# Homes of the buffers in the partition: the split weights, the rounded inputs and most of the gated tiles on one side of the middle

**Trace summary.** How to read it: one execution, slowest core, us unless ns; L and a number is a source line. 1 busy time by engine, 2 the same in 40 slices (tenths; PEclk the granted TensorE clock), 3 DMA queues, 4 the chain that set the end, 5 groups by cost and what they waited for, 6 DMA issues and landing times.

```text
span 857.5 us, 9558 instructions; the slowest of 8 cores (850.3 to 857.5 us)
## 1 busy us (share of the span) xinstructions
PE 815.1 (95%) x3583; PEld 648.9 (76%) x3583; DVE 560.8 (65%) x698; ACT 468.3 (55%) x636; POOL 7.9 (1%) x23
## 2 busy tenths in 40 slices
PE   6999999999999999979999898999999998979995
PEld 5888888888888888858888796888778886656663
DVE  4574444444442222248479678999899998688886
ACT  5452222222222322235555658887888778778765
POOL 0000000000000000010000001000000000000000
PEclk9999999999999999989999999999999999989997
DMA  7523222222224332322557969999999999999991
GB/s 204 173 83 114 94 93 92 93 97 96 98 86 134 93 92 86 99 81 92 145 176 222 283 188 323 320 337 319 330 331 328 330 329 328 325 332 320 339 318 49
DMA packets 50798, 170.94 MB, mean 199 GB/s; under 512 B 5432, under 2 KB 8760, under 8 KB 50752
## 3 DMA queue, kind: packets, MB, share of 16 engines
q1 hardware_dynamic: 50752, 170.33, 61.9%
HBM read 170.05 MB, written 0.26 MB: 199 GB/s over the span
## 4 chain that ended last, share of the span: by engine, by line
PE 84%; DVE 6%; ACT 4%; DMA 4%; issue 1%; DVEq 0%; SPq 0%; ACTq 0%
PE ps L1587 77%; DVE w_lo L1073 2%; DMA deep_mix<-stream 2%; PE ps L1593 2%; ACT w_hi L671 1%; DMA raw<-stream 1%; PE ps L1882 1%; DVE tail_lo L1073 1%; PE ps L1711 1%; PE ps L1900 1%; PE ps L1700 1%; DVE xt L1396 1%; DMA raw<-gate_up 0%; ACT b_p L995 0%; PE ps L1622 0%
## 5 line engine op out<-in xcount | busy, mean ns | idle before, releaser
L1073 DVE TENSOR_TENSOR w_lo<-raw,w_hi 128x1024 fp32r<-128x1024 f32 (+1 forms) x114 | 135.2, 1204 | 86.0 <-ACT w_hi L671 85.5
L1587 PE MATMUL ps<-x_hi,w_hi 128*128 128x512 f32 x392 | 154.1, 393 | 7.6 <-DVE x_lo L1100 7.5
L671 ACT ACTIVATE w_hi<-raw 128x1024 fp32r<-128x1024 f32 (+1 forms) x114 | 115.8, 1038 | 81.3 <-PE ps L1587 73.5
L1587 PE MATMUL ps<-x_hi,w_lo 128*128 128x512 f32 x392 | 153.5, 391 | 0.0
L1587 PE MATMUL ps<-x_lo,w_hi 128*128 128x512 f32 x392 | 153.5, 391 | 0.0
L1587 PEld LDWEIGHTS ps<-x_hi,w_hi 128*128 128x128 f32 x392 | 74.3, 189 | 23.7 <-issue 8.4
L1587 PEld LDWEIGHTS ps<-x_lo,w_hi 128*128 128x128 f32 x392 | 74.1, 189 | 15.5
L1587 PEld LDWEIGHTS ps<-x_hi,w_lo 128*128 128x128 f32 x392 | 74.2, 189 | 15.4
L1587 PE MATMUL ps<-w_hi,xs_hi 128*128 128x512 f32 (+1 forms) x180 | 73.3, 407 | 5.9 <-DVE xs_lo L1436 3.1
L1587 PE MATMUL ps<-w_lo,xs_hi 128*128 128x512 f32 (+1 forms) x180 | 71.1, 395 | 0.0
L1587 PE MATMUL ps<-w_hi,xs_lo 128*128 128x512 f32 (+1 forms) x180 | 71.1, 395 | 0.0
(11 more groups left out here) (282 smaller groups left out, 1462.7 us busy)
## 6 DMA issues: line engine op xcount, KB each, us to landing
raw<-stream SPq DMA_DIRECT2D x69, 512.0 KB, 11.9
deep_mix<-stream SPq DMA_DIRECT2D x54, 512.0 KB, 18.8
raw<-gate_up SPq DMA_DIRECT2D x41, 512.0 KB, 4.1
deep_x<-stream SPq DMA_DIRECT2D x36, 512.0 KB, 18.2
deep_x_hi<-stream SPq DMA_DIRECT2D x36, 512.0 KB, 18.7
deep_x_lo<-stream SPq DMA_DIRECT2D x36, 512.0 KB, 18.6
spare<-stream SPq DMA_DIRECT2D x18, 512.0 KB, 18.4
raw<-down SPq DMA_DIRECT2D x16, 512.0 KB, 3.9
```

What stands on the lines that cost most here:

```text
L671: act.activation(hi[:, at, cols], src[:, cols], ACT.Copy).then_inc(hi_split, 1)
L1073: dve.tensor_tensor(lo[:, at, cols], src[:, cols], hi[:, at, cols].bitcast(F32), ALU.subtract).then_inc(lo_split, 1)
L1587: ins = pe.matmul(dst, lhs, rhs, start=start and n == 0, stop=stop and n == 2)
```

**Starting point.**

| | before |
|---|---|
| time, median of 3 | 859.28 us |
| profiled execution | 859.2 us, span 857.5 us |
| TensorE matmuls busy | 815.1 us (95%), 3583 |
| TensorE weight loads busy | 648.9 us (76%) |
| VectorE busy | 560.8 us (65%) |
| ScalarE busy | 468.3 us (55%) |
| moved by DMA | 170.94 MB, mean 199 GB/s |

**Task.**

```python
def rmsnorm(x, g):
    return x * lax.rsqrt(jnp.mean(x * x, axis=-1, keepdims=True) + EPS) * g

def swiglu(h, w_gate, w_up, w_down):            # 1024 -> 2816 -> 1024
    return (jax.nn.silu(h @ w_gate) * (h @ w_up)) @ w_down

def reference(x, norm_g, ffn_w_gate, ffn_w_up, ffn_w_down, a_w_in, ...):   # x: 1 x 512 x 1024, float32
    for i in range(2):
        g = norm_g[i]
        x = x + 0.5 * rmsnorm(swiglu(rmsnorm(x, g[0]), ...first FFN of layer i...), g[1])
        # layer 0: mLSTM matrix memory; layer 1: attention over a window of 128 with sinks
        x = x + rmsnorm(mixer(rmsnorm(x, g[2]), ...), g[3])
        x = x + 0.5 * rmsnorm(swiglu(rmsnorm(x, g[4]), ...second FFN...), g[5])
    return x
```

**Modification.** Nothing that is computed, waited for or transferred changes; only the order in which the buffers are allocated, and so their byte offsets in a partition. Offsets in KB, counted from the allocations:

| buffers | before | after |
|---|---|---|
| `w_hi`, `w_lo` | 64-96 | 0-32 |
| `x_hi`, `x_lo` (and `y_ffn`, `deep_x_hi`, `deep_x_lo`) | 16-48 | 32-64 |
| region: `h_hi` | 118-162 | 64-108 |
| region: `h_lo` | 162-206 | 108-152 |
| in the region: `xs_hi`, `xs_lo` | 118-126 | 64-72 |
| in the region: `hs`, `at`, `tail` | above 118 | 72-108 |
| in the region: `xt`, `gains`, `deep_mix`, `m_k`, `m_e`, `x_whole` | above 118 | 108-152 |
| `x` (and `deep_x`), `raw` | 0-16, 48-64 | 152-184 |

```diff
@@ -206,11 +206,8 @@
-        with ExitStack() as own:
-            x = sb("x", [P, KT, T], F32, own)
-        with ExitStack() as own:
-            deep_x = sb("deep_x", [P, RING, UNIT], F32, own)
-        ctx.enter_context(nc.sbuf_tensor("x_room", [P, KT, T], F32))
+        w_hi = sb("w_hi", [P, RING, UNIT], F32R)
+        w_lo = sb("w_lo", [P, RING, UNIT], F32R)
         with ExitStack() as own:
             x_hi = sb("x_hi", [P, KT, T], F32R, own)
...
@@ -224,9 +221,61 @@
+        with ExitStack() as own:
+            h_hi = sb("h_hi", [P, FT, T], F32R, own)
+            h_lo = sb("h_lo", [P, FT, T], F32R, own)
+        with ExitStack() as own:
+            xs_hi = sb("xs_hi", [P, KT, TQ], F32R, own)
+            xs_lo = sb("xs_lo", [P, KT, TQ], F32R, own)
...
+            with ExitStack() as mix:
+                with ExitStack() as use:
+                    h_tok = sb("h_tok", [P, 2, WIDE], F32, use)
+                    hs_hi = sb("hs_hi", [P, 2, WIDE // P, TQ], F32R, use)
+                    hs_lo = sb("hs_lo", [P, 2, WIDE // P, TQ], F32R, use)
...
+                at_hi = sb("at_hi", [P, KT, TQ], F32R, mix)
+                at_lo = sb("at_lo", [P, KT, TQ], F32R, mix)
+                tail_hi = sb("tail_hi", [P, TAIL - RING, UNIT], F32R, mix)
+                tail_lo = sb("tail_lo", [P, TAIL - RING, UNIT], F32R, mix)
+            own.enter_context(nc.sbuf_tensor("near_room", [P, 9, D], F32))
+            xt = sb("xt", [P, D], F32, own)
+            gains = sb("gains", [P, 2, D], F32, own)
...
+            with ExitStack() as mix:
+                deep_mix = sb("deep_mix", [P, 6, UNIT], F32, mix)
...
+        ctx.enter_context(nc.sbuf_tensor("region", [P, 2 * FT, T], F32))
+
+        with ExitStack() as own:
+            x = sb("x", [P, KT, T], F32, own)
+        with ExitStack() as own:
+            deep_x = sb("deep_x", [P, RING, UNIT], F32, own)
+        ctx.enter_context(nc.sbuf_tensor("x_room", [P, KT, T], F32))
         raw = sb("raw", [P, RING, UNIT])
-        w_hi = sb("w_hi", [P, RING, UNIT], F32R)
-        w_lo = sb("w_lo", [P, RING, UNIT], F32R)
...
@@ -255,51 +304,6 @@
-        with ExitStack() as own:
-            h_hi = sb("h_hi", [P, FT, T], F32R, own)
-            h_lo = sb("h_lo", [P, FT, T], F32R, own)
...
-        ctx.enter_context(nc.sbuf_tensor("region", [P, 2 * FT, T], F32))
```

More of the change, by code:

```diff
@@ L225, in build @@
         ctx.enter_context(nc.sbuf_tensor("x_lo_room", [P, KT, T], F32))
+        with ExitStack() as own:
[5 more added lines that the diff above has]
+            with ExitStack() as mix:
+                m_v = sb("m_v", [P, TT, HEADS, DV1], F32, mix)
+                m_o = sb("m_o", [P, HEADS, DV], F32, mix)
+                og = sb("og", [P, HEADS, DV], F32, mix)
+                m_sc = sb("m_sc", [P, 2, TT, TQ], F32, mix)
+                m_q = sb("m_q", [P, KT // 2, TQ], F32, mix)
+                m_max = sb("m_max", [P, TQ], F32, mix)
+                m_max_hi = sb("m_max_hi", [P, TQ], F32R, mix)
+                m_max_lo = sb("m_max_lo", [P, TQ], F32R, mix)
+                pads = sb("pads", [HEADS, 2, T], F32, mix)
+            with ExitStack() as mix:
[3 more added lines that the diff above has]
+                    hs_lo = sb("hs_lo", [P, 2, WIDE // P, TQ], F32R, use)
+                with ExitStack() as use:
+                    q_tok = sb("q_tok", [P, D], F32, use)
+                    b_p = sb("b_p", [P, 8, P], F32, use)
+                    b_pt = sb("b_pt", [P, 8, P], F32, use)
+                mix.enter_context(nc.sbuf_tensor("use_room", [P, 3, D], F32))
+                at_hi = sb("at_hi", [P, KT, TQ], F32R, mix)
[5 more added lines that the diff above has]
+            gains = sb("gains", [P, 2, D], F32, own)
+            with ExitStack() as mix:
+                m_k = [sb(f"m_k{par}", [P, KT // 2, T], F32, mix) for par in range(2)]
+                m_e = sb("m_e", [P, TT, HEADS, TQ], F32, mix)
+            with ExitStack() as mix:
+                deep_mix = sb("deep_mix", [P, 6, UNIT], F32, mix)
+                with ExitStack() as use:
+                    kv_tok = sb("kv_tok", [P, 2 * P], F32, use)
+                    b_q = sb("b_q", [P, KT, CHUNK], F32, use)
+                    b_k = [[sb(f"b_k{g}{par}", [P, TQ], F32, use) for par in range(2)] for g in range(KV)]
+                with ExitStack() as use:
+                    fold = [sb(f"fold{j}", [P, WIDE], F32, use) for j in range(2)]
+                mix.enter_context(nc.sbuf_tensor("fold_room", [P, 2 * P + KT * CHUNK + 2 * KV * TQ], F32))
+                x_whole = sb("x_whole", [P, KT - WHOLE_K, TQ], F32, mix)
+                mask_hi = sb("mask_hi", [P, TQ], F32R, mix)
```

**Outcome.** New time over old: 0.993, so faster.

The changed kernel takes 851.69 us (851.11 to 852.86, four runs); the kernel before, measured once more beside it, takes 857.97 us (856.27 to 859.75, four runs). The ratio is 0.993 with a 95% interval of 0.991 to 0.995: 6.0 us less, between 4.3 and 7.7. Now and then an execution of any of these kernels comes out some per cent longer, with a lower granted clock on one half of the cores; such slow executions are left out of all times and ratios here. The profiled execution of the changed kernel took 851.11 us, its span 849.4 us.

The account below looks back on a forecast made before the run. TensorE was taken to bound the kernel up to about 540 us, then the full DMA stream with TensorE nearly full. 859.3 - 2.6 (h) - 1.3 (w with xs) - 0.4 (later) = 855.0 us, range 851.8 to 858.2.

Parts of the forecast that it names:

- TensorE sets the pace up to about 540 us: Whole kernel up to about 540 us: matmuls follow one another without idle time in the long stretches; afterwards DMA is full.
- a pair of operands on two sides of the middle: TensorE matmuls: operands on opposite sides of a partition middle, between 96 and 118 KB, cost about 7 ns more.
- those which read `h_hi` gain and `h_lo`'s mostly don't: 528 matmuls over the gated tiles: two thirds get both operands on one side, saving some 365 x 7 ns = 2.6 us.
- w with xs ahead of 560 us: Some 185 matmuls of w with xs in 440 to 560 us, on the path: 1.3 us saved.
- a tenth of 3.8 us: After 560 us: some 550 matmuls of w with xs, hs and at gain 3.8 us; stream-limited, so 0.4 us counted.
- the way to 861 us: Nearly full VectorE or ScalarE stretches: slowdown from raw and x lying across, or contention, cancels TensorE's gain; no separate chance given.

**Why the prediction was right in the direction and wrong in the reason.**

The main cause: TensorE steps from one matmul of 512 columns to the next in 226.7 ns when the home of the weights it loads and the home of what it streams differ by a multiple of 256 bytes, and in 233.3 ns when they differ by 32 bytes beyond that. In the kernel before the region with the gated tiles, xs, hs and tail started 32 bytes off against the split weights `w_hi` and `w_lo`; the new order happened to bring it to remainder 0. The kernel before with nothing but 32 unused bytes ahead of the region took 0.9946 of the old time (0.9928 to 0.9963), the whole change 0.993 (0.991 to 0.995), and the changed kernel with the region pushed 32 bytes off took 0.999 (0.997 to 1.0011). So the change did not gain by what it was made for.

- **That TensorE sets the pace up to about 540 us, and every nanosecond of a matmul there counts.** Right, and it goes on setting it to about 712 us (below). From the first to the last matmul over h the eight cores took 123.0 us before and 119.5 us after.
- **That a pair of operands on two sides of the middle costs 7 ns more than a pair on one side.** This is the step that failed. The size was right, 6.6 ns by the starts, and the reason was wrong: the rows compared pairs that differed in the side and in the remainder at once. With the homes as before and 32 bytes of padding the matmuls over h took 389 ns instead of 396; with the new homes and 32 bytes the other way they took 395. What should have warned: `tail_hi` with `xs_hi`, on one side, took 394 ns before, and not the 389 of x with w.
- **That of the matmuls over h those which read `h_hi` gain and `h_lo`'s mostly don't, 365 x 7 ns = 2.6 us.** Two thirds of 528 are 352, a small slip. Undersized, by the same wrong reason. `h_lo` was not brought to the side of the weights, and its matmuls fell to 389 ns as well: 528 x 6.6 ns = 3.5 us, which is the 3.5 us that the trace shows.
- **That w with xs ahead of 560 us gives 1.3 us, and all that comes after it a tenth of 3.8 us, because the stream is the limit.** This is the second step that failed. Together 1.7 us were forecast; with only the later buffers pushed 32 bytes off, the changed kernel took 0.9966 of the old time instead of 0.993, so they are worth about 3.1 us, with intervals of 1.3 and 1.7 us on the two ratios. (Behind 560 us the trace has 643 such matmuls and not 550; at a tenth that changes nothing.) The DMA engines were full, 332 GB/s at 540 to 560 us in both kernels, but from 505 to 719 us no compute engine of any core stood idle for a transfer, so TensorE and not the stream was the limit. The FFN from about 515 to 613 us gained, 100.4 to 98.2 us, of which 1.5 us is the step at like granted clock. The next FFN gained only 98.2 to 97.8 us, because the granted clock fell to half at its start on all eight cores of the changed kernel, and on one of eight before. Without that fall this FFN took 97.9 to 98.2 us with steps of 233 ns and 96.4 us, on the one core that shows it, with steps of 228 ns. From there to the end nothing was gained (135.8 and 135.9 us); what holds that stretch was not separated.
- **That VectorE and ScalarE don't slow down when raw and x lie across from w (the way to 861 us).** Right. The split of a unit from raw into tail takes 1221 ns before and after, and VectorE's busy time is 559.8 us after and 560.8 us before.

The forecast was 4.3 us less, 855.0 us. Measured were 851.69 us beside 857.97 us of the kernel before, 6.0 us less by the ratio, with 4.3 us at the edge of its interval. Taken by itself 851.69 us lies 0.1 us below the range of 851.8 to 858.2 us; the ratio applied to the 859.28 us known when it was made gives 853.3 us, inside it. The forecast lies near the result partly by luck: its price of 7 ns came from the right rows under the wrong name, and two terms were too small, one because `h_lo` gained too, one because the stream was taken for the limit where it wasn't.

**What to carry to other kernels.**

Before explaining a difference of some nanoseconds between matmuls of one shape by where buffers lie, write down the start address of both operands as built, and their difference modulo 256 bytes. A padding of 32 bytes is the cheapest experiment on any allocation order, and here it was worth as much as a new order of all the large buffers: put small tiles of odd size behind the large operands of TensorE, or pad after them. A DMA share of 1.00 does not make the stream the limit: look whether a compute engine stands idle for a transfer. And when a stage gains less than its matmuls do, compare cores by how often the granted clock fell in it before blaming something else.

**What the runs showed of the hardware that was not expected.**

- The step depends on two addresses of the same engine together, that of the weights it loads and that of what it streams. The Trainium skill, page "SBUF — State Buffer", section "A bandwidth-pool intuition that's wrong (but worth ruling out)", gives TensorE a "2nd independent read port for LDWEIGHTS". Here the two are not independent in time: with a difference of 32 bytes between the two homes a step takes 233.3 ns, with none 226.7 ns, in the same kernel with the same loads. The measurement decides. The other compute engines are not needed for it: the steps over h in which ScalarE and VectorE both stood idle took 233.4 ns in the kernel before (1752 of them on the eight cores) and 226.7 ns in the changed one (1696).
- The cost has a pattern. With a difference of -32 bytes the steps alternate between 231.7 and 235.0 ns from one matmul to the next, to 0.3 ns on all eight cores; with 64 bytes they go through three values, 231.7, 225.9 and 229.2 ns. No run here shows what in the engine counts that way.
- Only the difference matters. With w, x and h all 32 bytes past a multiple of 64 the steps over x and h are 226.8 and 226.7 ns.
- The cost lasts beyond the pair that causes it. tail with xs, always at remainder 0 to each other, took 230.1 ns a step before, 228.9 ns with the new homes pushed off by 32 bytes, and 227.3 ns in the kernels in which the region also matched w. The excess lies in the first seven matmuls behind a run of w with xs: 231.4 ns on average there before and 227.4 after, while the eighth to eleventh take 227.3 ns in both. What carries it over is not shown.
- The granted clock can take back what a shorter step gives. Behind the same idle times of TensorE, 1.82 and 0.54 us at the start of an FFN, the clock fell to half on one core of eight in the kernel before and on all eight in the changed one, and one such fall costs 1.1 to 1.8 us.
- The same Trainium skill, page "TensorE: Matmul & The Clock Gate", section "Wait — 56ns, not 53.3ns?", measures 215.7 ns between warm matmuls of 512 columns back to back. The best average step here is 226.7 ns at a granted clock of 1.00, with new weights loaded for each matmul.
